# Differential attention that takes its query tiles in a mixed order

## What was changed

The sixteen tiles of a head are taken in the order 0, 14, 1, 15, 2, 12, 3, 13, 4, 10, 5, 11, 6, 8, 7, 9, whose chunks number 1, 4, 1, 4, 1, 4, 1, 4, 2, 3, 2, 3, 2, 3, 2, 3. Positions in the pipeline and the buffers stay; only the query columns read, the diagonal and the rows stored follow the new order. The four outputs of a group are now two pairs of neighbouring tiles, so a store becomes two DMAs of two tiles each.

```diff
--- before.py
+++ after.py
@@ -903,7 +903,8 @@
 
 
 def attention(nc, tok, q_norm, k_norm, lam_q1, lam_k1, lam_q2, lam_k2, subln, ident_in, causal_in, mix):
-    units = [[min(CK, (i + 1) * P - j * CK) for j in range(i // 4 + 1)] for i in range(NT)]
+    order = [t for q in range(NT // 4) for t in (2 * q, NT - 2 - 2 * q, 2 * q + 1, NT - 1 - 2 * q)]
+    units = [[min(CK, (t + 1) * P - j * CK) for j in range(t // 4 + 1)] for t in order]
     first = [sum(len(u) for u in units[:i]) for i in range(NT)]
     CH = sum(len(u) for u in units)
     NPREP = 2 * 2 * (S // CK)
@@ -1006,6 +1007,10 @@
 
 
 
+        def long_rows(i):
+
+            return sum(1 for u in units[:i] if len(u) > 1)
+
         def prep_banks(i, j):
             if i < NT:
                 return []
@@ -1030,8 +1035,10 @@
                 def store(h, q):
 
                     at.hold(sp, onorm, (h * (NT // 4) + q + 1) * 2)
-                    sp.dma_start(mix[q * 4 * P:(q + 1) * 4 * P, bass.ds(h * P + HW, P)].rearrange("(t p) c -> p t c", p=P),
-                                 o[:, q * 4:q * 4 + 4, :]).then_inc(stored[q], 16)
+                    for a in range(2):
+                        t0 = order[q * 4 + a]
+                        sp.dma_start(mix[t0 * P:(t0 + 2) * P, bass.ds(h * P + HW, P)].rearrange("(t p) c -> p t c", p=P),
+                                     o[:, q * 4:q * 4 + 4, :].rearrange("p (t a) c -> p t a c", a=2)[:, :, a]).then_inc(stored[q], 16)
 
                 load(0)
                 for dst, src in ((ident, ident_in), (causal_f, causal_in)):
@@ -1063,7 +1070,7 @@
                     head(h, True)
                 store(NH - 1, NT // 4 - 1)
                 for q in range(NT // 4):
-                    sp.wait_ge(stored[q], 16 * NH)
+                    sp.wait_ge(stored[q], 32 * NH)
 
             @block.gpsimd
             def _(pool):
@@ -1150,7 +1157,7 @@
                     for i in range(NT + 3):
                         if i >= 1 and chunks(i - 1) > 1:
                             nj = chunks(i - 1)
-                            act.wait_ge(dl_ok, h * (NT - 4) + i - 4)
+                            act.wait_ge(dl_ok, h * (NT - 4) + long_rows(i))
                             act.activation(ex[:, :, 0:nj], dlt[:, :, 0:nj], ACT.Exp).then_inc(ex_ok, 1)
                         for j in range(4):
                             if j < chunks(i - 3):
@@ -1162,7 +1169,7 @@
                         if i >= 3:
                             act.wait_ge(pv_ok, h * CH + upto(i - 3, 4))
                             if (i - 3) % 4 == 0 and later(h):
-                                act.wait_ge(stored[(i - 3) // 4], h * 16)
+                                act.wait_ge(stored[(i - 3) // 4], h * 32)
                             act.activation(o[:, i - 3, :], psO[(i - 3) % 2][:, 0:P], ACT.Copy).then_inc(o_ok, 1)
                         if not last:
                             if 3 <= i < 7:
@@ -1266,7 +1273,7 @@
                     if i or later(h):
                         dve.wait_ge(stat_ok, h * NT + i)
                     if nj > 1:
-                        dve.wait_ge(ex_ok, h * (NT - 4) + i - 3)
+                        dve.wait_ge(ex_ok, h * (NT - 4) + long_rows(i + 1))
                         dve.wait_ge(exp_ok, (h * CH + upto(i, 4)) * 2)
                         own(h, dve.tensor_tensor(exs[:, :, 0:nj], ex[:, :, 0:nj], sums[:, u, :, 0:nj], ALU.mult))
                         own(h, dve.tensor_reduce(tot[:], exs[:, :, 0:nj], AX.X, ALU.add))
@@ -1376,7 +1383,7 @@
                     diag = j == len(units[i]) - 1
                     for c in range(2):
                         out = psS[n % 2][:, c, 0:w]
-                        q = qs[:, c, i * P:(i + 1) * P]
+                        q = qs[:, c, order[i] * P:(order[i] + 1) * P]
                         pe.matmul(out, q, khi[:, c, j * CK:j * CK + w], start=True, stop=False)
                         last = pe.matmul(out, q, klo[:, c, j * CK:j * CK + w], start=False, stop=not diag)
                         if diag:
@@ -1401,7 +1408,7 @@
                     for k in range(units[i][j] // P):
                         t = j * 4 + k
                         last = pe.matmul(psO[i % 2][:, 0:P], wT[:, n % 2, k, :], v[:, bass.ds(h, 1), t, :].rearrange("p a c -> p (a c)"),
-                                         start=(t == 0), stop=(t == i))
+                                         start=(t == 0), stop=(t == order[i]))
                     last.then_inc(pv_ok, 1)
 
                 def head(h, last):
```

## The computation

```python
def attend_block(args):                       # one block of 128 queries
    qb, blk = args
    scores = jnp.einsum("bqhcd,bkhcd->bhcqk", qb, k)
    q_pos = blk * Q_BLOCK + jnp.arange(Q_BLOCK)
    mask = key_pos[None, :] <= q_pos[:, None]
    probs = jax.nn.softmax(jnp.where(mask, scores, MASK_VALUE), axis=-1)
    weights = probs[:, :, 0] - lam * probs[:, :, 1]
    return jnp.einsum("bhqk,bkhv->bqhv", weights, v)

o = lax.map(attend_block, (q_blocks, jnp.arange(n_blocks)))
...
o = rms_norm(o, subln) * (1.0 - lam_init)
```

## Where the time went without the edit

| | |
|---|---|
| median of 3 runs | 2853.64 us (2852.56 to 2857.46) |
| the profiled execution: own time | 2853.66 us |
| its span | 2852.0 us |
| TensorE matmul busy | 2528.8 us (89%) |
| VectorE busy | 1963.4 us (69%) |
| ScalarE busy | 1661.0 us (58%) |
| GpSimd busy | 688.1 us (24%) |
| product with the values (L1403), all four heads, first to last start | 957.9 to 1444.2 us |

### Profiler output for the unedited kernel

The page is one execution under the profiler, slowest core; times in us unless marked ns, Lnnn a source line. Parts: engine busy times, 40 slices in busy tenths (PEclk is TensorE's granted clock), DMA queues, the critical chain, the costliest instruction groups (busy, mean ns, idle before and its releaser), DMA issues. The chain is left out here.

```text
span 2852.0 us, 40902 instructions
## 1 busy us (share of the span) xinstructions
PE 2528.8 (89%) x12996; PEld 2119.7 (74%) x12996; DVE 1963.4 (69%) x2756; ACT 1661.0 (58%) x2759; POOL 688.1 (24%) x640
## 2 busy tenths in 40 slices
PE   7999999996674687878879996999999999997998
PEld 5878788774673576757768885888888888886886
DVE  3354555455575888898943447999999999996443
ACT  4537456463122676767832224888888888885442
POOL 1132323235111454454610011000000000002332
PEclk9999999998898899989989997999999999998999
DMA  5556757566995110100044325446464666313442
GB/s 182 199 187 242 258 179 276 201 218 248 344 332 174 49 38 12 38 8 8 12 176 148 141 109 200 147 151 232 155 229 157 237 237 241 129 45 136 138 147 89
DMA packets 187691, 459.59 MB, mean 161 GB/s; under 512 B 14880, under 2 KB 59040, under 8 KB 185504
## 3 DMA queue, kind: packets, MB, share of 16 engines
q1 hardware_dynamic: 155552, 312.03, 31.6%
q0 software_dynamic: 32000, 145.84, 13.6%
HBM read 324.06 MB, written 133.76 MB: 161 GB/s over the span
## 5 line engine op out<-in xcount | busy, mean ns | idle before, releaser
L2166 DVE TENSOR_TENSOR moe_wl<-moe_w,keep_wh 128x1024 fp32r<-128x1024 f32 x564 | 655.6, 1216 | 46.8 <-ACT keep_wh L2092 46.4
L2092 ACT ACTIVATE keep_wh<-moe_w 128x1024 fp32r (+1 forms) x564 | 564.7, 1053 | 62.7 <-PE moe_psU L2248 36.8
L1085 POOL TENSOR_SCALAR att_pr<-att_pr,att_coef 128x512 f32<-128x512 f32 (+3 forms) x160 | 228.7, 1442 | 241.4 <-DVE att_coef L1275 154.7
L604 PE MATMUL in_psM<-in_whi,in_hhi 128*128 128x512 f32 x640 | 254.8, 398 | 28.3 <-ACT in_hhi L370 19.4
L604 PE MATMUL in_psM<-in_whi,in_hlo 128*128 128x512 f32 x640 | 252.9, 395 | 0.0
L604 PE MATMUL in_psM<-in_wlo,in_hhi 128*128 128x512 f32 x640 | 252.8, 395 | 0.0
L1137 ACT ACTIVATE att_pr<-att_psS,att_nm 128x512 f32<-128x512 f32 (+3 forms) x320 | 196.5, 621 | 91.0 <-DVE att_nm L1252 88.9
L482 DVE TENSOR_TENSOR in_wlo<-in_wraw,in_whi 128x2048 fp32r<-128x2048 f32 (+1 forms) x64 | 132.4, 2068 | 146.3 <-ACT in_whi L378 146.3
L1380 PE MATMUL att_psS<-att_khi,att_qs 128*128 128x512 f32 (+3 forms) x320 | 147.3, 461 | 71.0 <-ACT att_pr L1137 67.8
L1252 DVE TENSOR_REDUCE att_nm<-att_psS 128x2 f32<-128x1024 f32 (+3 forms) x160 | 169.9, 1063 | 40.4 <-PE att_psS L1383 23.6
L1403 PE MATMUL att_psO<-att_v,att_wT 128*128 128x128 f32 (+1 forms) x1088 | 156.7, 288 | 15.2 <-ACT att_wT L1146 15.1
(11 more groups left out here) (328 smaller groups left out, 6268.7 us busy)
## 6 DMA issues: line engine op xcount, KB each, us to landing
in_wraw<-w_in SPq DMA_DIRECT2D x48, 1024.0 KB, 6.7
decayed<-in_o POOLq DMA_DIRECT2D x16, 2564.0 KB, 10.1
rec_qk<-decayed SPq DMA_DIRECT2D x16, 2564.0 KB, 10.3
moe_w<-w_gate SPq DMA_DIRECT2D x16, 2048.0 KB, 10.5
moe_w<-w_up SPq DMA_DIRECT2D x16, 2048.0 KB, 15.3
moe_w<-w_down SPq DMA_DIRECT2D x16, 2048.0 KB, 21.1
y_rows<-moe_y POOLq DMA_DIRECT2D x47, 512.0 KB, 4.2
tok<-in_st POOLq DMA_DIRECT2D x80, 256.0 KB, 3.7
```

The lines of the kernel that those rows point to most:

```text
L604: last = pe.matmul(out_, l, r, start=(k == 0 and i == 0), stop=(k == KD - 1 and i == 2))
L1085: pool.tensor_scalar(pr1[:, i % 3, cut], pr1[:, i % 3, cut], coef[:, i % 2, 1, j:j + 1], None, ALU.mult).then_inc(scaled, 1)
L2092: act.activation(wh[:, ring(t, n)], raw(n, slot), ACT.Copy).then_inc(wh_ok, 1)
L2166: dve.tensor_tensor(wl[:, ring(t, n)], raw(n, slot), wh[:, ring(t, n)].bitcast(F32), ALU.subtract).then_inc(wl_ok, 1)
```

## On the chip

Run time went up by 2.2%.

| | before | after |
|---|---|---|
| median of 4 runs each | 2853.1 us (2848.4 to 2857.5) | 2917.0 us (2915.2 to 2920.5) |
| ratio to before | 1 | 1.0223, 95% interval 1.0208 to 1.0237 |
| the profiled execution: own time, span | 2853.66, 2852.0 us | 2917.84, 2915.9 us |
| TensorE matmul busy | 2528.8 us | 2557.8 us |
| VectorE busy | 1963.4 us | 1949.5 us |

The kernel became 64 us slower, while VectorE and GpSimd have less busy time than before, so what is lost on VectorE is waiting. The loss lies in attention. The next two fences are the store's issues, before and after, in the view of one tile (duration min/median/max in ns, then first and last start in us).

The account below looks back on a forecast made before the run. Attention was taken as bound by VectorE, TensorE close behind. Pairs lose about 12 us a head, drain and start give back 4 times 1.15 and about 3: net about 18 us over four heads, 2871 us, 8 in 10 between 2838 and 2904.

Parts of the forecast that it names:

- attention is bound by VectorE with TensorE close behind: Attention, two middle heads: VectorE busy 228.6 of 264 us, TensorE 211.9; the change removes no work, only moves its mixture.
- ScalarE copies the second chunk of weights only after the short tile's exponentials: Short steps of the first eight positions: this order makes a step about 6 us, with VectorE work for 3.
- a short and a long step together take 15.5 us where their share took 12.5: First eight positions of a head: long step about 9.5 us, short about 6; four pairs lose about 12 us.
- the second half (2 and 3 chunks) stays as it is: Last eight positions of a head, alternating 2 and 3 chunks: no change in time claimed.
- the drain, with 8 chunks to turn instead of 12, gives back 4.6 us a head: End of each head: fewer chunks left to turn, giving back 4 times 1.15 us.
- the start of a head fills about 3 us sooner: Start of each head: the pipeline fills sooner, giving back about 3 us.
- the split stores are off the path: Output stores of attention: halving them was claimed to cost no time.
- The forecast's other side: Short steps let VectorE catch up; only drain and filling count: 6 us a head less, 2830 us; chance of faster 0.27.

## Looking back

### Why the forecast had the direction right and the size wrong

The main cause: in the alternating order a step with one chunk of scores has four chunks of another tile to transpose, copy and multiply with the values (to turn, in short), and the next long tile's scores come only behind that chain, so VectorE stands idle. A step is one round of the pipeline, in which a tile's scores are computed and the tile three positions before is turned. VectorE's waits for scores grew from 39.2 us to 119.6 us, and the kernel took 2917.0 us instead of 2853.1. With the last turns of each long tile moved into the following long step, and its first two copies put ahead of the short tile's exponentials, in the same order of tiles, it took 2856.5 us: 60 of the 64 us came back. Spreading alone gave 2877.2 us, the copies alone 2881.7 us, so the two shares (40 and 35 us) overlap. In the steps of positions 4 to 7 of the second head VectorE's idle time of 9.5 us fell to 8.2 and 8.3 us with either move alone and to 2.3 us with both.

- That attention is bound by VectorE with TensorE close behind, so that steps with an uneven mixture lose time: right. Maxima and exponentials took as long as before (1063 and 621 ns); VectorE's idle time in the second head went from 16.0 to 35.9 us.
- That ScalarE copies the second chunk of weights only after the short tile's exponentials, and so delays the turns: right, and under-sized. The forecast gave the whole short step 6 us, 3 of them idle for VectorE; the trace has 7.0 and 7.7 us with 3.8 and 4.1 idle. It priced a chunk's turn on TensorE at 1.15 us, which is four value products of 288 ns; a chunk of four blocks has eight of them in the trace (1088 for 544 transposed blocks), and from one chunk's products to the next it took 1.43 us (1139.42 to 1140.85 us). TensorE's wait for weights alone rose from 15.1 to 48.4 us. The chain goes maximum, two exponentials, two copies, products, and only then scores of the next tile and their latency.
- That a short and a long step together take 15.5 us where their share took 12.5, and four such pairs lose 12 us a head: this is the term that was mis-sized. The two pairs of positions 4 to 7 in the second head took 17.2 and 17.1 us, of which the long steps, forecast at 9.5 us, took 10.3 and 9.4. The sum also left out that the last two long tiles of the first half are turned in positions 8 and 10, where VectorE is idle 3.2 and 5.3 us.
- That the second half (2 and 3 chunks) stays as it is: wrong. With only the first eight positions alternating the kernel took 2903.2 us, 14 us less.
- That the drain, with 8 chunks to turn instead of 12, gives back 4.6 us a head: the direction was right. The last position with its drain went from 34.7 to 27.2 us, 7.5 us, but this position also has one chunk less of scores, maxima and combine, and the drain's own share of it was not separated.
- That the start of a head fills about 3 us sooner: not seen. The first long step has no combine to fill it, and VectorE is idle 3.7 us in it; over the first four positions the idle time grew from 2.0 to 5.3 us.
- That the split stores are off the path: right. With them alone, and the tiles by length, the kernel took 2851.6 us against 2851.3.

Per head the forecast was 12 us lost and 7 to 8 given back, 18 us over four heads; measured are 14.9 us net in the second head, which with the 7.5 us of its end makes 22.4 lost before it. The forecast's other side, short steps in which VectorE catches up without waiting and 6 us a head are gained, did not occur; these 6 us also don't match the forecast's own terms for drain and filling, which add up to 7.6. In the profiles 4.5 us of the difference arose ahead of attention, in code that is the same: attention's first transposes start at 933.7 us before and 938.2 us after. In the six other kernels they start between 934.3 and 937.0 us, so this is at least in part variation between executions.

Two things stay open. First, in attention TensorE's busy time rose from 403.4 to 428.9 us for the same matmuls, at a mean granted clock of 0.90 against 0.93; how much of the 64 us this is was not separated (the kernel with both moves has 410.8 us at 0.92). The idle time of the short steps doesn't hang on it: in position 4 the granted clock was 1.00 in all four heads, and VectorE was idle 3.8 to 4.7 us there. In position 10 a part may be the clock's: VectorE was idle 4.7, 5.3 and 5.8 us at 0.62, 0.57 and 0.65, and 3.5 us at 1.00 in the last head, which prepares no next head. Second, issuing the next tile's first scores between the transposes, on TensorE only, took 2917.9 us, no gain. VectorE's wait for scores fell to 63.2 us, but one of 39.6 us for ScalarE arose. Whether that move would help with the copies in front as well was not tried.

The Trainium skill, "PSUM — Partial Sum Buffer", section "Engine vs sequencer instructions", says that ScalarE's, VectorE's and GpSimd's queues are strictly first in, first out, and that matmuls start and finish in program order. For ScalarE the trace agrees: in one short step the second chunk's transposes had ended at 1136.05 us, and its copy began at 1138.77, behind the exponentials of 1137.43 and 1138.11.

### What to carry to other kernels

In a pipeline whose engines walk through fixed steps, look at the mixture of work in each step on each engine, not at the sum over two steps: here every pair of neighbours had five chunks of scores, and 2.2% were lost. When the order of items changes, the interleaving inside a step has to change with it, on every engine that takes part; moving it on TensorE alone only turned VectorE's wait for TensorE into one for ScalarE. Follow the chain of a step to the instruction that restarts the bounding engine, with each latency, before pricing it by busy times.

### What the runs showed of the hardware

VectorE had less busy time after the change, partly for a reason nobody planned: in each of the first three heads one normalisation of outputs no longer met a GpSimd instruction. Before, in the second head, on VectorE and then on GpSimd (timeline):

```profile
1120.61 2.43 DVE L1236 TENSOR_TENSOR att_dup<-att_qk,att_rs 128x2048 f32<-128x2048 f32 x1
1122.96 4.09 DVE L1300 TENSOR_TENSOR att_o<-att_o,att_ors 128x512 f32<-128x512 f32 x1
```

```profile
1121.10 5.40 POOL L1075 TENSOR_TENSOR att_dup<-att_qk,att_rs 128x2048 f32<-128x2048 f32 x1
```

The normalisation of 128x512 took 4.09 us while GpSimd's multiplication ran, against 0.68 us without it. The group by line before, and then after:

```profile
L1300 DVE TENSOR_TENSOR att_o<-att_o,att_ors 128x512 f32<-128x512 f32 x16 | 21.5, 1341 | 0.6 <-ACT att_ors L1192 0.6
```

```profile
L1307 DVE TENSOR_TENSOR att_o<-att_o,att_ors 128x512 f32<-128x512 f32 x16 | 10.9, 684 | 0.6 <-ACT att_ors L1199 0.6
```

So 21.5 us became 10.9, a gain of about 10 us within the loss. GpSimd's own instruction took 5.40 us here, of which VectorE's 2.43 us instruction covered the beginning, and its mean fell from 4.57 to 3.61 us. The Trainium skill, "SBUF — State Buffer", section "Who interferes with whom", says that a VectorE instruction with two SBUF inputs contends with a GpSimd one that reads SBUF, that the port pair they share is an exclusive lock, and that the order of issue decides which of the two blocks. The trace agrees: the normalisation ended at 1127.05 us, 0.55 us after GpSimd's instruction ended at 1126.50.
